# Two tokens per product in the compress stage, with positions as columns and key rows formed by VectorE

## The chip, the cores and the metric

One core of one Trainium2 chip. The metric is the device time in microseconds (us) of one execution, the median over executions of the same program. Engines are called as the profile calls them: PE is TensorE (PEld its weight loads), DVE is VectorE, ACT is ScalarE, POOL is GpSimd, SP is SyncE, whose queue starts most transfers.

## The reference

One layer of a decoder: sequence 2048, width 1024, float32. A combined projection gives queries, six groups of keys and values, gates and a convolution input; then sparse attention with three branches, a convolution, a merge, a mixture of 32 experts and a per-layer input. The change is in the first branch, where overlapping blocks of 32 tokens (one every 16, so 127 blocks) are compressed to one key and one value each, for two heads of keys (g) and for keys and values (a) with their own weights:

```python
def compress(kv_raw, pe, w1, w2):
    b, s, g, dh = kv_raw.shape
    nc = (s - CMP_BLOCK) // CMP_STRIDE + 1
    idx = np.arange(nc)[:, None] * CMP_STRIDE + np.arange(CMP_BLOCK)[None, :]
    blk = kv_raw[:, idx] + pe[None, None, :, None, :]
    blk = blk.transpose(0, 1, 3, 2, 4).reshape(b, nc, g, CMP_BLOCK * dh)
    return jax.nn.gelu(blk @ w1) @ w2
```

Here CMP_BLOCK is 32, CMP_STRIDE 16, dh 64, the hidden width 128. The first product sums over 32 x 64 = 2048 numbers for each block. The compressed keys are then normalised. Attention adds terms that depend on positions (a slope per head times the distance); the kernel gets these from extra rows of its key matrices, the "key rows".

## The kernel before

The kernel is a sequence of stages: constants, projection (`project`), `compress`, `split_keys`, `attend`, `merge`, `route`, `experts`, `combine`. Each stage has one program per engine, ordered by semaphores, and ends in a barrier of all engines (`all_engine_barrier`, line 101, in `Sems.clear`): no engine begins the next stage before all have ended this one, and nothing of a later stage is started ahead. No planner stands over `compress`; its order is the order written in the five functions of lines 497 to 585.

When `compress` begins, `K.kvT` (SBUF, 128 partitions x 2 x 2048 tokens) holds the raw keys (a = 0) and values (a = 1), transposed: partitions 0 to 63 are head g = 0, 64 to 127 head g = 1. The steps:

- SP (lines 497 to 506) loads the positions (32 tokens x 64, for a = 0 and 1), `w2`, a gain, and then the first weights `w1`. These lie in memory as 2048 x 128 per a and are brought in as (64 numbers of a token) x (32 tokens) x 128, twice: once to partitions 0 to 63 and once to 64 to 127, since the two heads lie on different partitions. That is four transfers of 1 MB.
- PE (lines 509 to 538) transposes the positions (L512). Then, for a and g, it sums 32 products in PSUM (L520): for each token l of a block, 64 rows of weights by the 127 columns l, l+16, l+32, ... of `kvT`. Behind the two heads come 32 products of one column (L527) that put the positions through the same weights. Then come the second product with `w2` (L533) and a transpose of the keys (L537).
- ACT (lines 541 to 558) copies the transposed positions out of PSUM (L543), the position result as a bias (L547), does GELU with that bias (L550, which needs a table load), copies the values (L554), squares the keys (L555) and writes `K.kcT` (L558).
- DVE (lines 561 to 572) only works in the tail: a sum of squares (L563), the normalisation (L565, L570).
- POOL (lines 575 to 585) builds masks (`make_masks`, line 182): four masks of 128x128, `m_cmp`, `has_cmp`; then, in `key_rows` (line 208), partitions 64 to 95 of `kselT`, `kwinT` and `kcT`, each by an iota and two or three passes of affine_select over it; then the block rows, partitions 96 to 127 of `kselT` (L224, L227). In the tail it does the reciprocal root (L583, L585).

The next stage, `split_keys`, begins with an ACT copy of `kselT` (L608). Prices that the prediction takes from elsewhere are those of `attend` (L853, L910, L1120), `merge` (L1343, L1395), `experts` (L1760) and `combine` (L2003).

Of the kernel before, what the change touches and what calls it, by code (L numbers as in the profile page):

```python
# [10 lines left out]
ALU = mybir.AluOpType  # L11
# [4 lines left out]
P = 128  # L16
SEQ = 2048
# [4 lines left out]
NH, NKV, HD = 8, 2, 64  # L22
# [5 lines left out]
WINDOW = 512  # L28
# [8 lines left out]
NEG = -1e30  # L37
# [143 lines left out]

def make_masks(nc, K, put):


    put(nc.gpsimd.memset(K.m_old[:, :], 0.0))
    put(nc.gpsimd.affine_select(out=K.m_old[:, :], in_=K.m_old[:, :], compare_op=ALU.is_gt, fill=NEG,
# [20 lines left out]
                                channel_multiplier=1))  # L207
    def key_rows(buf, n, base, step, ones):

        r = buf[HD:96, :, :]  # L210
        put(nc.gpsimd.iota(r, [[0, NKV], [step, n]], base=base, channel_multiplier=0,
                           allow_small_or_imprecise_dtypes=True))
        put(nc.gpsimd.affine_select(out=r, in_=r, compare_op=ALU.is_equal, fill=0.0, base=0,
                                    pattern=[[0, NKV], [0, n]], channel_multiplier=1))
        for row in range(1, 1 + ones):
            put(nc.gpsimd.affine_select(out=r, in_=r, compare_op=ALU.not_equal, fill=1.0, base=-row,
                                        pattern=[[0, NKV], [0, n]], channel_multiplier=1))
    key_rows(K.kselT, SEQ, 0, 1, 2)
    key_rows(K.kwinT, WINDOW + SEQ, -WINDOW, 1, 2)
    key_rows(K.kcT, P, CMP_BLOCK - 1, CMP_STRIDE, 1)  # L220
    put(nc.gpsimd.memset(K.kwinT[HD:HD + 1, :, 0:WINDOW], NEG))

    r = K.kselT[96:P, :, :]
# [249 lines left out]
def compress(nc, K):  # L473

    with ExitStack() as ctx:
        sb, ps = bufs(nc, ctx, "c_")
        w1 = sb("w1", [P, 2, CMP_BLOCK, CMP_HID])
        w2 = sb("w2", [P, 2, HD])
        pos, posT = sb("pos", [CMP_BLOCK, 2, HD]), sb("posT", [HD, 2, CMP_BLOCK])
        bias = sb("bias", [P, 2])  # L480
# [4 lines left out]
        H = [ps(f"H{i}", [P, 512]) for i in range(4)]  # L485
        PB = [ps(f"PB{i}", [P, 512]) for i in range(2)]
        O, T = ps("Oc", [P, 4, HD]), ps("Tc", [P, 512])
        S = Sems(nc, ctx, "c")
        s_w = [S("w1k"), S("w1v")]
        s_l, s_pt, s_pe, s_b, s_bs = S("loads"), S("posT_psum"), S("posT"), S("bias_psum"), S("bias")  # L490
        s_h, s_g, s_o, s_sq, s_ss, s_rr, s_row = (S("hid_psum"), S("hid"), S("out"), S("sq"), S("ss"), S("rr"),
# [5 lines left out]
        @block.sync  # L497
        def _(sp):
            for a in range(2):
                sp.dma_start(pos[:, a, :], K.cmp_pos[0, a]).then_inc(s_l, 16)  # L500
                sp.dma_start(w2[:, a, :], K.cmp_w2[0, a]).then_inc(s_l, 16)
            sp.dma_start(gain[:, :], K.k_norm_g[0, 0].partition_broadcast(P)).then_inc(s_l, 16)
            for a in range(2):
                src = K.cmp_w1[0, a].rearrange("(l d) h -> d l h", d=HD)
                for g in range(NKV):
                    sp.dma_start(w1[g * HD:g * HD + HD, a, :, :], src).then_inc(s_w[a], 16)

        @block.tensor
        def _(pe):
# [5 lines left out]
            for a in range(2):  # L515
                pe.wait_ge(s_w[a], 32)
                for g in range(NKV):
                    rows = slice(g * HD, g * HD + HD)
                    for l in range(CMP_BLOCK):
                        last = nc.tensor.matmul(H[2 * a + g][:, 0:NC], w1[rows, a, l, :],  # L520
                                                K.kvT[rows, a, l:l + CMP_STRIDE * (NC - 1) + 1:CMP_STRIDE],
                                                start=(l == 0), stop=(l == CMP_BLOCK - 1))
                last.then_inc(s_h, 1)
                if a == 0:
                    pe.wait_ge(s_pe, 1)
                for l in range(CMP_BLOCK):
                    last = nc.tensor.matmul(PB[a][:, 0:1], w1[0:HD, a, l, :], posT[:, a, l:l + 1],  # L527
                                            start=(l == 0), stop=(l == CMP_BLOCK - 1))
                last.then_inc(s_b, 1)
            for a in range(2):  # L530
# [10 lines left out]
        def _(act):  # L541
            act.wait_ge(s_pt, 1)
            nc.scalar.copy(posT[:, :, :].rearrange("p a l -> p (a l)"), T[0:HD, 0:2 * CMP_BLOCK])\  # L543
                .then_inc(s_pe, 1)
            for a in range(2):
                act.wait_ge(s_b, a + 1)
                nc.scalar.copy(bias[:, a:a + 1], PB[a][:, 0:1]).then_inc(s_bs, 1)  # L547
                act.wait_ge(s_bs, a + 1)
# [11 lines left out]
        @block.vector  # L560
        def _(dve):
            dve.wait_ge(s_sq, 1)
            nc.vector.tensor_reduce(ss[0:NC, :], sq[0:NC, :, :], AX, ALU.add).then_inc(s_ss, 1)  # L563
# [11 lines left out]
        def _(pool):  # L575
            c = Chain(pool, s_mk)

            def put(ins):
                c.mark(ins)
                c.sync()  # L580
            make_masks(nc, K, put)
            pool.wait_ge(s_ss, 1)
# [1531 lines left out]
```

## Time and profile before

| | us |
|---|---|
| median of 3 runs (4311.38 to 4314.0) | 4312.65 |
| the profiled execution | 4312.85 |
| its span, first to last instruction | 4311.2 |
| TensorE busy | 3914.0 (91%) |
| VectorE, ScalarE, GpSimd busy | 1654.9, 942.9, 441.5 |
| mean granted TensorE clock | 0.947 of full |

The page of the profile divides the span into 40 slices; `compress` fills most of the sixth and part of the seventh, where the granted clock is shown as 6 tenths. A full clock of 1.00 is 2.4 GHz, 0.50 is 1.2 GHz. In a timeline a line can stand for several instructions of one kind (x125): it has the start of the first, the time from there to the end of the last, and in brackets the idle time before and what ended it. In a list of groups the mean is the length of one instruction; matmuls overlap, so their spacing is shorter than that. "Issue" of a transfer and its "landing" are apart by the time that it took with all that was queued ahead.

### The profile page before, as it was taken

The numbers are of one execution on the slowest core, as the hardware profiler recorded it, in microseconds if no ns is written. First come the engines' busy times: TensorE is split into PE (matmuls) and PEld (weight loads), VectorE is DVE, ScalarE is ACT, GpSimd is POOL, SyncE is SP. The second block draws the span as 40 slices with busy tenths as digits, with TensorE's granted clock in tenths as the row PEclk, the third lists the DMA queues.
The fourth block names the chain that finished last, engine by engine and source line by source line (L and its number), as shares of the span: only waits on it lengthen the run. The fifth ranks groups of instructions, "written<-read, shape, count | busy, mean of one in ns | idle before, by whom it ended". The sixth has DMA issues, their size and how long they took to land. (4 is left out here: it accounts for less than half of the span.)

```text
span 4311.2 us, 38119 instructions
## 1 busy us (share of the span) xinstructions
PE 3914.0 (91%) x12454; PEld 2008.9 (47%) x12455; DVE 1654.9 (38%) x4251; ACT 942.9 (22%) x1824; POOL 441.5 (10%) x596
## 2 busy tenths in 40 slices
PE   6999977999999998489999999949999999999899
PEld 3555565555555554134444444434444444444344
DVE  1111103454555554676777677640000000000344
ACT  1211102444444444000111111101111111111232
POOL 1111143111112211000000000000000000000221
PEclk9999966999899998699999999969999999999899
DMA  3111125000000000401011111137746457556332
GB/s 134 52 49 44 42 53 201 10 6 8 8 6 11 11 11 8 164 31 50 32 42 50 42 38 45 39 137 282 277 161 224 161 219 282 215 196 236 124 124 92
DMA packets 178890, 421.90 MB, mean 98 GB/s; under 512 B 11733, under 2 KB 40409, under 8 KB 178808
## 3 DMA queue, kind: packets, MB, share of 16 engines
q1 hardware_dynamic: 145808, 311.96, 20.6%
q10 hardware_dynamic: 20200, 62.61, 3.8%
q0 software_dynamic: 12800, 46.27, 3.0%
q8 instruction: 46, 0.75, 0.1%
q14 instruction: 36, 0.29, 0.0%
HBM read 332.81 MB, written 88.01 MB: 98 GB/s over the span
## 5 line engine op out<-in xcount | busy, mean ns | idle before, releaser
L1432 DVE SCALAR_TENSOR_TENSOR d_conv_acc<-d_conv_in,d_conv_tapsT,d_conv_acc 128x128 f32<-128x128 f32 x2040 | 540.9, 344 | 0.0
L465 PE MATMUL a_Z<-w_proj,a_hT 128*128 128x512 f32 (+1 forms) x1280 | 506.9, 557 | 0.7 <-ACT a_hT L342 0.7
L1335 PE MATMUL d_G<-w_merge,d_hT 128*128 128x512 f32 x1024 | 449.9, 598 | 3.5 <-DMA d_hT<-hT_d 3.5
L1778 PE MATMUL e_Y<-w_down,e_hT 128*128 128x512 f32 x752 | 333.9, 597 | 33.9 <-issue 33.9
L465 PEld LDWEIGHTS a_Z<-w_proj,a_hT 128*128 128x128 f32 x1280 | 242.9, 191 | 254.0 <-issue 239.0
L1760 PE MATMUL e_G<-w_gate,e_xT 128*128 128x512 f32 x752 | 333.5, 597 | 0.9 <-DVE e_xT L1809 0.9
L1764 PE MATMUL e_U<-w_up,e_xT 128*128 128x512 f32 x752 | 330.4, 592 | 0.0
L1041 ACT ACTIVATE b_pT_ring<-b_X 128x512 f32<-128x512 f32 x412 | 244.5, 598 | 319.9 <-PE b_X L963 237.4
L1335 PEld LDWEIGHTS d_G<-w_merge,d_hT 128*128 128x128 f32 x1024 | 194.1, 192 | 236.8 <-issue 236.8
L978 PE MATMUL b_O<-b_pT_ring,vsel 128*65 128x512 f32 x544 | 276.8, 603 | 1.4 <-ACT b_pT_ring L1041 1.4
L1813 DVE TENSOR_TENSOR e_h_rows<-e_U,e_silu 128x512 f32<-128x512 f32 x47 | 32.5, 692 | 620.4 <-PE e_U L1764 620.4
L1136 DVE TENSOR_REDUCE b_max_sel<-b_X 128x1 f32<-128x512 f32 (+2 forms) x280 | 179.2, 672 | 211.9 <-PE b_X L910 150.9
L1778 PEld LDWEIGHTS e_Y<-w_down,e_hT 128*128 128x128 f32 x752 | 139.0, 190 | 201.1 <-issue 201.1
L1760 PEld LDWEIGHTS e_G<-w_gate,e_xT 128*128 128x128 f32 x752 | 143.9, 191 | 182.5 <-issue 182.5
L1764 PEld LDWEIGHTS e_U<-w_up,e_xT 128*128 128x128 f32 x752 | 142.9, 190 | 179.9 <-issue 179.9
L1961 PE MATMUL f_G<-w_ple_gate,f_h3T 128*128 128x512 f32 x512 | 224.5, 597 | 0.8 <-ACT f_h3T L1921 0.8
L1403 PE MATMUL d_X<-d_w_o,d_mixedT 128*128 128x512 f32 x512 | 223.7, 595 | 0.0
L1818 DVE COPY e_y_rows<-e_Y 128x512 f32<-128x512 f32 x47 | 32.5, 691 | 365.3 <-PE e_Y L1778 365.3
L962 PE MATMUL b_X<-b_q_high_twice,keyA 128*128 128x512 f32 x272 | 147.2, 541 | 21.3 <-ACT b_q_low_sel L1027 12.4
L910 PE MATMUL b_X<-keyB,b_q_high 128*128 128x512 f32 (+3 forms) x320 | 158.0, 554 | 0.4
L1961 PEld LDWEIGHTS f_G<-w_ple_gate,f_h3T 128*128 128x128 f32 x512 | 98.0, 192 | 124.4 <-issue 124.4
L1403 PEld LDWEIGHTS d_X<-d_w_o,d_mixedT 128*128 128x128 f32 x512 | 96.7, 191 | 116.1 <-issue 116.1
(352 smaller groups left out, 4631.2 us busy)
## 6 DMA issues: line engine op xcount, KB each, us to landing
w_gate<-in_w_exp_gate SPq DMA_DIRECT2D x32, 2048.0 KB, 11.5
w_up<-in_w_exp_up SPq DMA_DIRECT2D x32, 2048.0 KB, 16.4
w_down<-in_w_exp_down SPq DMA_DIRECT2D x32, 2048.0 KB, 22.1
y_d<-e_y_rows ACTq DMA_DIRECT2D x47, 512.0 KB, 9.1
y_d<-zero_row SPq DMA_DIRECT2D x1, 16384.0 KB, 53.6
w_proj<-in_w_in SPq DMA_DIRECT2D x4, 2048.0 KB, 15.0
a_x_rows<-in_x SPq DMA_DIRECT2D x16, 512.0 KB
hT_d<-a_hT SPq DMA_DIRECT2D x16, 512.0 KB, 2.6
```

Source lines behind the costliest of these rows:

```text
L465: last = nc.tensor.matmul(Z[n][:, 0:m], hT[:, k, :], w[:, k, o:o + m], start=(k == 0), stop=(k == KD - 1))
L910: last = nc.tensor.matmul(out, qM[p][rows, g * HPG + r0 + r, :], rhs, start=True, stop=not (tail or old))
L978: last = nc.tensor.matmul(O[br][g][0:HD + 1, :], v, PT[:, exp_of[st] % RING, :], start=st == every[0], stop=st == every[-1])
L1041: last = nc.scalar.activation(PT[:, k % RING, :], b[:, :, :].rearrange("p c k -> p (c k)"), ACT.Exp)
L1136: nc.vector.tensor_reduce(mx[br][:, h:h + m, s], src, AX, ALU.max).then_inc(s_fD, 1)
L1335: last = nc.tensor.matmul(G[b][:, :], hT[:, k, :], K.wm[half][:, k, ts(b, HALF)], start=(k == 0), stop=(k == KD - 1))
L1403: last = nc.tensor.matmul(X[b][:, :], mT[:, k, :], wo[:, k, ts(b, HALF)], start=(k == 0), stop=(k == KD - 1))
L1432: ins = nc.vector.scalar_tensor_tensor(acc[:, k, :], src, cwT[:, k, t:t + 1], acc[:, k, :], ALU.mult, ALU.add)
L1760: last = nc.tensor.matmul(G[:, :], xT[:, k, :], wg[par][:, k, :], start=(k == 0), stop=(k == KD - 1))
L1764: last = nc.tensor.matmul(U[:, :], xT[:, k, :], wu[par][:, k, :], start=(k == 0), stop=(k == KD - 1))
L1778: last = nc.tensor.matmul(Y[b][:, :], hT[:, k, :], wd[par][:, k, ts(b, 512)], start=(k == 0), stop=(k == KF - 1))
L1961: lastt = nc.tensor.matmul(G[b][:, :], hT[:, k, :], wg[:, k, ts(b, 512)], start=(k == 0), stop=(k == KD - 1))
```

## The change

- `w1` is loaded once per a, as (2 tokens x 64 numbers = 128 rows) x 16 pairs x 128: two transfers of 1 MB.
- A new buffer `kv2` holds pairs of tokens for each a and g: partitions 0 to 63 have token t, partitions 64 to 127 token t+1. It is filled with copies of `kvT`, four by ACT (g = 0) and four by DVE (g = 1). Behind the 2048 tokens it has 32 columns with the transposed positions, copied by ACT out of PSUM.
- PE sums 16 products of 128 rows and 129 columns for each a and g. Column 128 is what the position products gave; ACT copies it as the bias. Column 127 isn't used. The position products and their PSUM buffers are gone.
- POOL makes a small matrix `pick` (a memset and 7 affine_selects on 32x1), the iota of `kselT` and that of `kcT`, then the masks and block rows as before. DVE forms the key rows as position x pick column + pick column, for `kwinT` in two parts, `kselT` and `kcT`, behind two waits on POOL's iotas.

```diff
--- before.py
+++ after.py
@@ -179,9 +179,18 @@
             sp.wait_ge(s_pad, 32)
 
 
-def make_masks(nc, K, put):
-
-
+def make_masks(nc, K, put, pick, s_pos):
+
+
+    rows = pick[HD:96, :]
+    put(nc.gpsimd.memset(rows, 0.0))
+    for col, row, v in ((0, 0, 1.0), (1, 1, 1.0), (1, 2, 1.0), (2, 1, 1.0), (3, 0, NEG), (3, 1, 1.0), (3, 2, 1.0)):
+        put(nc.gpsimd.affine_select(out=rows[:, col:col + 1], in_=rows[:, col:col + 1], compare_op=ALU.not_equal,
+                                    fill=v, base=-row, pattern=[[0, 1]], channel_multiplier=1))
+    for buf, n, base, step in ((K.kselT, SEQ, 0, 1), (K.kcT, P, CMP_BLOCK - 1, CMP_STRIDE)):
+        nc.gpsimd.iota(buf[HD:96, :, :], [[0, NKV], [step, n]], base=base, channel_multiplier=0,
+                       allow_small_or_imprecise_dtypes=True).then_inc(s_pos, 1)
+        nc.gpsimd.wait_ge(s_pos, 1 + (buf is K.kcT))
     put(nc.gpsimd.memset(K.m_old[:, :], 0.0))
     put(nc.gpsimd.affine_select(out=K.m_old[:, :], in_=K.m_old[:, :], compare_op=ALU.is_gt, fill=NEG,
                                 base=0, pattern=[[1, P]], channel_multiplier=-1))
@@ -205,21 +214,6 @@
     put(nc.gpsimd.affine_select(out=K.has_cmp[:, 0:1], in_=K.has_cmp[:, 0:1], compare_op=ALU.is_ge,
                                 fill=0.0, base=-(CMP_BLOCK - 1), pattern=[[0, 1]],
                                 channel_multiplier=1))
-    def key_rows(buf, n, base, step, ones):
-
-        r = buf[HD:96, :, :]
-        put(nc.gpsimd.iota(r, [[0, NKV], [step, n]], base=base, channel_multiplier=0,
-                           allow_small_or_imprecise_dtypes=True))
-        put(nc.gpsimd.affine_select(out=r, in_=r, compare_op=ALU.is_equal, fill=0.0, base=0,
-                                    pattern=[[0, NKV], [0, n]], channel_multiplier=1))
-        for row in range(1, 1 + ones):
-            put(nc.gpsimd.affine_select(out=r, in_=r, compare_op=ALU.not_equal, fill=1.0, base=-row,
-                                        pattern=[[0, NKV], [0, n]], channel_multiplier=1))
-    key_rows(K.kselT, SEQ, 0, 1, 2)
-    key_rows(K.kwinT, WINDOW + SEQ, -WINDOW, 1, 2)
-    key_rows(K.kcT, P, CMP_BLOCK - 1, CMP_STRIDE, 1)
-    put(nc.gpsimd.memset(K.kwinT[HD:HD + 1, :, 0:WINDOW], NEG))
-
     r = K.kselT[96:P, :, :]
     put(nc.gpsimd.memset(r, 0.0))
     for g in range(NKV):
@@ -474,20 +468,23 @@
 
     with ExitStack() as ctx:
         sb, ps = bufs(nc, ctx, "c_")
-        w1 = sb("w1", [P, 2, CMP_BLOCK, CMP_HID])
+        PAIRS = CMP_BLOCK // 2
+        w1 = sb("w1", [P, 2, PAIRS, CMP_HID])
+        kv2 = sb("kv_pairs", [P, 2, NKV, SEQ + CMP_BLOCK])
+        pick = sb("row_pick", [P, 4])
         w2 = sb("w2", [P, 2, HD])
-        pos, posT = sb("pos", [CMP_BLOCK, 2, HD]), sb("posT", [HD, 2, CMP_BLOCK])
+        pos = sb("pos", [CMP_BLOCK, 2, HD])
         bias = sb("bias", [P, 2])
         hid = sb("hid", [P, 4, P])
         gain = sb("gain_c", [P, HD])
         sq, nrm, row = sb("sq_c", [P, NKV, HD]), sb("nrm_c", [P, NKV, HD]), sb("row_c", [P, NKV, HD])
         ss, ms, rr = sb("ss_c", [P, NKV]), sb("ms_c", [P, NKV]), sb("rr_c", [P, NKV])
         H = [ps(f"H{i}", [P, 512]) for i in range(4)]
-        PB = [ps(f"PB{i}", [P, 512]) for i in range(2)]
         O, T = ps("Oc", [P, 4, HD]), ps("Tc", [P, 512])
         S = Sems(nc, ctx, "c")
         s_w = [S("w1k"), S("w1v")]
-        s_l, s_pt, s_pe, s_b, s_bs = S("loads"), S("posT_psum"), S("posT"), S("bias_psum"), S("bias")
+        s_l, s_pt, s_bs = S("loads"), S("posT_psum"), S("bias")
+        s_kv, s_pos, s_row0 = [S("k_pairs"), S("v_pairs")], S("positions"), S("row_chain")
         s_h, s_g, s_o, s_sq, s_ss, s_rr, s_row = (S("hid_psum"), S("hid"), S("out"), S("sq"), S("ss"), S("rr"),
                                                   S("row"))
         s_t, s_p = S("kT"), S("pool_chain")
@@ -501,9 +498,7 @@
                 sp.dma_start(w2[:, a, :], K.cmp_w2[0, a]).then_inc(s_l, 16)
             sp.dma_start(gain[:, :], K.k_norm_g[0, 0].partition_broadcast(P)).then_inc(s_l, 16)
             for a in range(2):
-                src = K.cmp_w1[0, a].rearrange("(l d) h -> d l h", d=HD)
-                for g in range(NKV):
-                    sp.dma_start(w1[g * HD:g * HD + HD, a, :, :], src).then_inc(s_w[a], 16)
+                sp.dma_start(w1[:, a, :, :], K.cmp_w1[0, a].rearrange("(m p) h -> p m h", p=P)).then_inc(s_w[a], 16)
 
         @block.tensor
         def _(pe):
@@ -513,20 +508,14 @@
                                            K.ident[0:CMP_BLOCK, 0:CMP_BLOCK])
             last.then_inc(s_pt, 1)
             for a in range(2):
-                pe.wait_ge(s_w[a], 32)
+                pe.wait_ge(s_w[a], 16)
+                pe.wait_ge(s_kv[a], 6)
                 for g in range(NKV):
-                    rows = slice(g * HD, g * HD + HD)
-                    for l in range(CMP_BLOCK):
-                        last = nc.tensor.matmul(H[2 * a + g][:, 0:NC], w1[rows, a, l, :],
-                                                K.kvT[rows, a, l:l + CMP_STRIDE * (NC - 1) + 1:CMP_STRIDE],
-                                                start=(l == 0), stop=(l == CMP_BLOCK - 1))
+                    for m in range(PAIRS):
+                        last = nc.tensor.matmul(H[2 * a + g][:, 0:NC + 2], w1[:, a, m, :],
+                                                kv2[:, a, g, 2 * m:2 * m + CMP_STRIDE * (NC + 1) + 1:CMP_STRIDE],
+                                                start=(m == 0), stop=(m == PAIRS - 1))
                 last.then_inc(s_h, 1)
-                if a == 0:
-                    pe.wait_ge(s_pe, 1)
-                for l in range(CMP_BLOCK):
-                    last = nc.tensor.matmul(PB[a][:, 0:1], w1[0:HD, a, l, :], posT[:, a, l:l + 1],
-                                            start=(l == 0), stop=(l == CMP_BLOCK - 1))
-                last.then_inc(s_b, 1)
             for a in range(2):
                 pe.wait_ge(s_g, a + 1)
                 for g in range(NKV):
@@ -539,12 +528,22 @@
 
         @block.scalar
         def _(act):
-            act.wait_ge(s_pt, 1)
-            nc.scalar.copy(posT[:, :, :].rearrange("p a l -> p (a l)"), T[0:HD, 0:2 * CMP_BLOCK])\
-                .then_inc(s_pe, 1)
+            def pairs(a, half):
+                rows = slice(half * HD, half * HD + HD)
+                return nc.scalar.copy(kv2[rows, a, 0, 0:SEQ - half], K.kvT[0:HD, a, half:SEQ])
             for a in range(2):
-                act.wait_ge(s_b, a + 1)
-                nc.scalar.copy(bias[:, a:a + 1], PB[a][:, 0:1]).then_inc(s_bs, 1)
+                for half in range(2):
+                    pairs(a, half).then_inc(s_kv[a], 1)
+                if a == 0:
+                    act.wait_ge(s_pt, 1)
+                for half in range(2):
+                    n = CMP_BLOCK - half
+                    posT = T[0:HD, a * CMP_BLOCK + half:(a + 1) * CMP_BLOCK]
+                    nc.scalar.copy(kv2[half * HD:half * HD + HD, a, :, SEQ:SEQ + n],
+                                   posT.unsqueeze(1).to_broadcast([HD, NKV, n])).then_inc(s_kv[a], 1)
+            for a in range(2):
+                act.wait_ge(s_h, a + 1)
+                nc.scalar.copy(bias[:, a:a + 1], H[2 * a][:, NC + 1:NC + 2]).then_inc(s_bs, 1)
                 act.wait_ge(s_bs, a + 1)
                 for g in range(NKV):
                     last = nc.scalar.activation(hid[:, 2 * a + g, 0:NC], H[2 * a + g][:, 0:NC],
@@ -559,6 +558,21 @@
 
         @block.vector
         def _(dve):
+            for a in range(2):
+                for half in range(2):
+                    rows = slice(half * HD, half * HD + HD)
+                    nc.vector.tensor_copy(kv2[rows, a, 1, 0:SEQ - half], K.kvT[HD:P, a, half:SEQ]).then_inc(s_kv[a], 1)
+
+            def key_rows(buf, src, k, b):
+                return nc.vector.tensor_scalar(buf, src, k, pick[HD:96, b:b + 1], ALU.mult, ALU.add)
+            sel, win = K.kselT[HD:96, :, :], K.kwinT[HD:96, :, :]
+            dve.wait_ge(s_pos, 1)
+            key_rows(win[:, :, 0:WINDOW], sel[:, :, 0:WINDOW], 0.0, 3).then_inc(s_row0, 1)
+            key_rows(win[:, :, WINDOW:], sel, pick[HD:96, 0:1], 1)
+            dve.wait_ge(s_row0, 1)
+            key_rows(sel, sel, pick[HD:96, 0:1], 1)
+            dve.wait_ge(s_pos, 2)
+            key_rows(K.kcT[HD:96, :, :], K.kcT[HD:96, :, :], pick[HD:96, 0:1], 2)
             dve.wait_ge(s_sq, 1)
             nc.vector.tensor_reduce(ss[0:NC, :], sq[0:NC, :, :], AX, ALU.add).then_inc(s_ss, 1)
             dve.wait_ge(s_rr, 1)
@@ -578,7 +592,7 @@
             def put(ins):
                 c.mark(ins)
                 c.sync()
-            make_masks(nc, K, put)
+            make_masks(nc, K, put, pick, s_pos)
             pool.wait_ge(s_ss, 1)
             nc.gpsimd.tensor_scalar(ms[0:NC, :], ss[0:NC, :], 1.0 / HD, EPS, ALU.mult, ALU.add).then_inc(s_p, 1)
             pool.wait_ge(s_p, 1)
```

## Rows read from the trace of the kernel before

**Rows 1.** Stretches: length, busy (PE, PEld, DVE, ACT, POOL), granted clock, DMA share, GB/s
```profile
580.00:596.79 16.79, 0.31 (x2) 0.18 (x2) 0.00 (x0) 0.21 (x1) 14.88 (x16) 0.50 0.93 150
596.79:676.81 80.02, 80.02 (x384) 80.01 (x384) 0.00 (x0) 2.07 (x4) 30.04 (x12) 0.50 0.16 23
676.81:683.42 6.61, 2.56 (x10) 2.04 (x9) 0.87 (x3) 1.74 (x7) 0.92 (x2) 0.50 0.00 0
```

**Rows 2.** TensorE timeline (start, length, engine, line); its groups by shape (busy, mean ns)
```profile
596.79 26.70 PE L520 MATMUL c_H<-kvT,c_w 64*128 64x127 f32 x125 [11.34 <-DMA c_w<-in_cmp_w]
...
L520 PE MATMUL c_H<-kvT,c_w 64*128 64x127 f32 x256 | 54.7, 393 | 11.3 <-DMA c_w<-in_cmp_w 11.3
L527 PE MATMUL c_PB<-c_posT,c_w 64*128 64x1 f32 x128 | 27.6, 348 | 0.0
```

**Rows 3.** Timeline of ScalarE and VectorE in the stage and just behind it
```profile
585.49 0.21 ACT L543 COPY c_posT<-c_Tc 64x64 f32<-64x64 f32 x1 [9.47 <-PE c_Tc L512]
679.42 0.29 DVE L563 TENSOR_REDUCE c_ss_c<-c_sq_c 127x2 f32<-127x128 f32 x1 [104.88 <-ACT c_sq_c L555]
683.42 3.70 ACT L608 CAST keyB<-kselT 128x2048 fp32r<-128x2048 f32 x2 [0.80 <-PEq L101]
```

**Rows 4.** Timeline of GpSimd in the stage
```profile
580.38 0.20 POOL L185 MEMSET m_old<- 128x128 bf16 x1 [13.02 <-POOLq L101]
584.52 3.55 POOL L211 IOTA kselT<- 32x4096 f32 x1
619.93 3.51 POOL L224 MEMSET kselT<- 32x4096 f32 x1
623.58 4.38 POOL L227 TENSOR_SCALAR_AFFINE_SELECT kselT<-kselT 32x2048 f32<-32x2048 f32 x2
679.87 0.19 POOL L583 TENSOR_SCALAR c_ms_c<-c_ss_c 127x2 f32<-127x2 f32 x1 [51.92 <-DVE c_ss_c L563]
```

**Rows 5.** Timeline of TensorE, transposes at the high clock
```profile
2712.73 1.04 PE L1395 MATMUL d_T<-ident,d_h_rows 128*128 128x128 f32 x8
```

**Rows 6.** Timeline and stretch of the 66-row window scores at the low clock
```profile
717.15 0.77 PE L910 MATMUL b_X<-b_keyB_win,b_q_high 66*128 66x512 f32 x1
...
723.70:727.70 4.00, 3.78 (x21) 2.58 (x20) 2.46 (x5) 0.57 (x1) 0.00 (x0) 0.50 1.03 424
```

**Rows 7.** Two other starts from the low clock, timelines and stretches
```profile
1805.54 5.28 PE L1343 MATMUL d_Y<-d_w_attn,d_oT 128*128 128x512 f32 x8 [0.77 <-ACT d_cT L1278]
...
1808.00:1810.00 2.00, 2.00 (x5) 0.91 (x4) 2.00 (x9) 0.00 (x0) 0.00 (x0) 0.81 0.00 0
...
2894.99 10.12 PE L1760 MATMUL e_G<-w_gate,e_xT 128*128 128x512 f32 x16 [0.86 <-DVE e_xT L1809]
...
2901.00:2903.00 2.00, 2.00 (x6) 0.95 (x5) 0.00 (x0) 0.00 (x0) 0.00 (x0) 0.99 0.00 0
```

**Rows 8.** Weight loads (issue, us to landing, stretch); rate slices of the gluT store
```profile
582.26 14.08 SPq L506 DMA_DIRECT2D c_w<-in_cmp_w  x4
...
c_w<-in_cmp_w SPq DMA_DIRECT2D x1, 1024.0 KB, 8.7
...
583.70:591.00 7.30, 0.31 (x2) 0.18 (x2) 0.00 (x0) 0.21 (x1) 7.03 (x5) 0.50 1.11 186
...
GB/s 0 0 0 0 0 0 0 0 0 0 0 0 0 0 0 0 0 0 0 0 0 0 0 0 0 0 0 0 0 0 0 41 283 336 352 360 332 320 74 0
```

**Rows 9.** Groups by shape (busy, mean ns): instructions from SBUF to SBUF
```profile
L611 ACT CAST keyA<-keyB 64x2048 fp32r<-64x2048 f32 x2 | 3.7, 1896 | 0.0
...
L2003 DVE COPY f_x_keep<-f_x 128x1024 f32<-128x1024 f32 x16 | 11.1, 694 | 0.5
L618 DVE TENSOR_TENSOR keyA<-kselT,keyB 64x2048 fp32r<-64x2048 f32 x2 | 4.5, 2282 | 0.7 <-ACT keyB L608 0.7
```

**Rows 10.** Timelines where a VectorE copy met a GpSimd instruction
```profile
698.17 3.21 POOL L853 TENSOR_TENSOR b_keyA_win<-kwinT,b_keyB_win 64x1280 fp32r<-64x1280 f32 x1
698.56 2.85 DVE L1120 COPY b_q_extra<-b_q_tile 128x16 f32<-128x16 f32 x1
```

## The prediction

> **What bounds the kernel now.** I read the stretches first: the compress stage is all that the change touches. From 580 us, where its first instructions run, to 596.79 TensorE does two tiny transposes (0.31 us of 16.79). From there to 676.81 it is busy for 80.02 of 80.02 us with 384 products, at a granted clock of 0.50, the 1.2 GHz level. Then a tail of 6.61 us ends at 683.42, where the next stage's first ScalarE copy begins [rows 1]. Next I read TensorE's timeline and its groups by shape: 256 product records of 64 rows by 127 columns (L520) and 128 records of 64 rows by one column (L527). The code has 128 and 64 of them, so each float32 product is two records. All 384 fill 80.02 us, 0.208 us a record, whether they move 127 columns or one [rows 1, 2]. The weight side paces the one-column ones: both kinds load 128 columns of weights. Third, the loads: TensorE's first product waited 11.34 us for the weights [rows 2]. Last, the other engines: ScalarE does one small copy before 636 us, VectorE's first instruction of the stage is at 679.42 after 104.88 us of idling, and GpSimd works from 580.38 to 627.96 and then waits [rows 3, 4]. So the chain is: weight load, 384 products, tail. Everything before 580 and behind 683.42 is untouched and is moved as a block, since each stage ends in a barrier of all engines.
>
> **The change, part by part.**
>
> *Products.* Two tokens per product: 16 products for each of four (a, g), 64 in all, 128 records instead of 384. The position products vanish; their result comes out as column NC+1 of the same products, 129 columns for 127. At the low clock I price a record at 0.215 us, that is 0.212 us of today's (26.70 us for 125 or so records) times 129/127: 128 x 0.215 = 27.5 us. At the high clock half of 0.208 would be 0.104; the nearest rows are eight 128x128 float32 transposes in 1.04 us, which with the last one's own 0.27 us taken off is 0.110 us a record [rows 5]. I take 0.110.
>
> *Clock.* This decides 11 us. Today's 64-row products kept TensorE busy without a gap for 80 us and the clock stayed 0.50 [rows 1]. Later the 66-row products of the window scores did the same: 3.78 of 4.00 us busy and still 0.50 [rows 6]. Streams of 128-row products raise it: products of L1343 begin at 1805.54, and the stretch 1808 to 1810 has 0.81, so it rose at 1808.76, 3.2 us in; those of L1760 begin at 2894.99, and 0.99 from 2901 puts the rise at 2901.04, 6.0 us in [rows 7]. The new products have 128 rows. I expect the rise 4.7 us into them, between the two. The first half (64 records) is then 22 records in 4.7 us and 42 at 0.110, 9.3 us; the second half is 64 at 0.110, 7.0 us. Products: 16.3 us, between 15.6 (rise after 3.2 us) and 17.0 us (after 6.0).
> [...]
>
> *Start of the products.* Today two of the four 1 MB loads had to land. Now one is needed. The first is issued at 582.26, the loads' bytes flow from 583.7 at 186 GB/s, and the first landed 8.7 us after issue, at 591.0 [rows 8]. The new load has the same 2048 pieces of 512 bytes, but over 128 partitions instead of 64. The nearest row with 512-byte pieces over 128 partitions is the store of gluT: 283 to 360 GB/s in its slices [rows 8]. At 186 GB/s 1.05 MB takes 5.6 us, at 340 it takes 3.1, so the landing lies between 588.5 and 591.0. I take 588.8. The second load, behind it on the same queue, lands between 592 and 596.8, before the first half of the products ends at 598.1, so it costs nothing.
> The Trainium skill, "SBUF — State Buffer", section "Door 1: The DMA port swizzle", says that a transfer to 64 partitions reaches half of the ports and gives 196 GB/s at 1 MiB against 328 over all 128. The trace's 186 GB/s agrees with the first figure. By the second, an estimate, the load would take 3.2 us.
>
> *Pair copies.* ScalarE makes four of 64x2048 and four tiny ones, VectorE four of 64x2048. A 64x2048 copy on ScalarE took 1.90 us [rows 9]. For k: 580.0 plus 3.8, then the wait for the position transposes (their copy ran at 585.49 today [rows 3]), then two tiny copies: 586.0. For v: about 590.2. VectorE's float32 copy of 128x1024 took 0.694 us, so 2048 columns at most 1.39; without its fast mode it would be like the 2.28 us of the two-operand L618 [rows 9]. Four: 5.6 to 9.1 us, done by 589.6 at the latest, and the k pair by 584.8. All this lies under the load, with 2.8 us to spare for k; should it be gone, each us late is a us on the end.
>
> *Key rows and masks.* GpSimd today: 12 small mask instructions in 4.14 us (580.38 to 584.52, 0.345 each), key rows to 619.93, then the block rows, 3.51 and 4.38 us [rows 4]. New: 8 small ones for the picks (2.8), one iota of 3.55 with its gap (3.6), one small iota (0.4), the masks (4.1), the block rows (8.1): 19.0 us, done at 599.4. VectorE's key rows: 32x1024, twice 32x4096, 32x256. By the 0.694 us for 1024 columns at most 0.7 + 2 x 2.8 + 0.2 = 6.5 us; without the fast mode about twice that. They start when GpSimd's first iota is done, about 587, and end by 594 to 600. The products end at 605.1, so both are hidden. GpSimd is next asked 3.06 us into the tail (679.87 today), VectorE 2.6 us in. What is queued behind VectorE's two waits is the reduce of the tail alone.
> A collision costs something here: VectorE's 128x16 copy took 2.85 us and ended with GpSimd's running L853 (698.17 + 3.21) [rows 10]. If every VectorE instruction of the stage shut GpSimd out, the two would queue: 599.4 + 12.1 = 611.5, against 608.2 when GpSimd is wanted, 3.3 us late. Gaps between GpSimd's small instructions and the shorter true VectorE times take most of that off. I take 0.5, from 0 to 3.3.
> The Trainium skill, "SBUF — State Buffer", section "Who interferes with whom", says that a two-port VectorE instruction and a GpSimd one exclude each other entirely. It speaks against the change, and its result is the full queue just priced.
>
> *Tail.* 6.61 us now. Bias copy and GELU keep their place. At the high clock TensorE's few products save up to 0.6: 6.0 to 6.6, I take 6.3. The table load of GELU falls beside the second half of the products as before.
>
> *Sum.* 588.8 + 9.3 + 7.0 + 6.3 + 0.5 = 611.9 against 683.42: 71.5 us. The profiled execution took 4312.85 us (span 4311.2 and 1.65 around it); less 71.5 it is 4241.3. Its time is 0.2 above the median of the runs shown, which is nothing beside the other terms. Forecast 4241. Its own range: landing +2.2/-0.3, clock +0.7/-0.7, tail and queue +3.1/-0.8: 4239 to 4246.
>
> **The rivals.**
> *The clock stays low.* For it: it did so for 80 us here, and these are again short moving streams with a weight load each. Against it: rows 7. Products 27.5, tail 6.6: 588.8 + 27.5 + 6.6 = 622.9, gain 60.5, 4252.3.
> *The clock rises, the products don't follow.* The moving columns are read with a step of 16 elements. At the low clock that cost nothing (0.212 us for 127 columns, as 0.208 with one), but no row shows a stepped stream at the high clock. Bounds 0.104 and 0.215 us a record; at the upper one the time is the low clock's, about 4252, halfway it is 4246.
> The Trainium skill, "SBUF — State Buffer", in the note on cachelines of "Door 1", says that steps beyond a 16-byte line pay a penalty; steps of 64 bytes are such.
> *Slower: VectorE and GpSimd starve each other.* Place: the pair copies and key rows against iota and masks. Price: the 3.3 us above if each waits once; the stage gets no shorter only if GpSimd's 19 us of work are stretched past 679.87, more than fivefold. The row of 2.85 us shows one tiny instruction stretched that far, but by a wait for one instruction, which isn't repeated for long ones. 4313 or above.
> *The change doesn't do what it says.* If the pair copies, not the weights, come last (a ScalarE copy that needs a table, a slow VectorE copy), the start slips from 588.8 to some 592: 4244 to 4245.
>
> **How the numbers follow.** Forecast (high clock, hidden copies) 0.70; clock stays low 0.12; products don't follow, wholly or half, 0.10; late start 0.05; slower 0.02; a change that can't be told from none 0.01. Measurement tells 0.2% (8.6 us) from no change. Every case but the last two gains more than 55 us: faster 0.97. The range reaches from 4238, just below the forecast's own, over the low-clock case with a late load or queue, to 4255.
>
> **What would show each step.** Granted clock 0.50 at the first products and 1.00 some 3 to 6 us later; the products as 128 records of 128 rows, 0.11 us apart; first product at 588 to 591 released by the weight load, not by a copy; GpSimd done by 600 to 609 and the tail's GpSimd instruction released by VectorE's reduce; VectorE's 64x2048 copies at 1.2 to 1.4 us; next stage's first copy 6 to 7 us behind the last product. It would be wrong if the clock stayed 0.50, if a stretch behind the stage changed its own length by more than 3 us, or if the number of expert blocks changed through rounding.

## The result and the profile after

The changed kernel takes 4264.04 us (median of 4 runs, 4263.65 to 4267.13), the kernel before 4312.07 beside it (4311.38 to 4314.0): a ratio of 0.9889, interval 0.9872 to 0.9907. It is 48 us faster. The forecast was a gain of 71.5 us, a time of 4241 and a range from 4238 to 4255: the prediction was wrong.

The profiled execution took 4267.13 us (span 4265.5). Against [rows 1] its stage shrank from 103.44 us (579.98, SP's first instruction, to 683.42) to 43.79 (580.70 to 624.49): 59.65 us, where 71.5 were forecast. The stage began 0.72 us later. And the rest of the kernel, from the next stage's first ScalarE copy to the end of the span, grew from 3627.8 to 3641.0 us: 13.2 us that the forecast had at nothing. Together 59.65 - 0.72 - 13.2 = 45.7, the distance of the two profiled executions.

First the stretches of the changed kernel (length; busy PE, PEld, DVE, ACT, POOL; granted clock; DMA share; GB/s): the stage in its three parts, then slices around the start of the products.

```profile
580.70:589.88 9.18, 0.31 (x2) 0.18 (x2) 4.89 (x4) 7.82 (x6) 7.69 (x9) 0.50 0.61 159
589.88:618.23 28.35, 28.34 (x129) 26.89 (x130) 5.89 (x4) 2.65 (x7) 16.26 (x17) 0.93 0.10 27
618.23:624.49 6.26, 1.70 (x10) 1.13 (x8) 0.87 (x3) 1.75 (x7) 0.91 (x2) 0.75 0.00 0
588.00:592.00 4.00, 2.12 (x9) 2.12 (x10) 1.27 (x2) 2.44 (x4) 3.72 (x4) 0.50 1.04 287
592.00:596.00 4.00, 4.00 (x20) 3.88 (x20) 4.00 (x2) 0.00 (x0) 3.94 (x2) 0.75 0.15 42
596.00:600.00 4.00, 4.00 (x20) 3.76 (x19) 0.62 (x2) 0.00 (x0) 3.06 (x11) 1.00 0.00 0
```

The clock does rise: 0.75 is half of 0.50 and half of 1.00, so it rose at 594.0, 4.1 us into the products. But the count of records doesn't follow: 9 in the first 2.12 us at 0.50, 20 in the 4 us with the rise, 20 in the 4 us at 1.00 (a record that lies across the edge of a slice counts in both). TensorE is busy throughout, at twice the clock, and gets no further.

The timeline of the changed kernel answers to [rows 2 to 4]; lines of the view that the reading doesn't need are left out.

```profile
580.72 3.82 ACT L533 COPY c_kv_pairs<-kvT 64x2048 f32<-64x2048 f32 x2 [4.17 <-PEq L101]
580.75 4.99 DVE L564 COPY c_kv_pairs<-kvT 64x2048 f32<-64x2048 f32 x4 [5.70 <-PEq L101]
582.17 4.90 POOL L188 TENSOR_SCALAR_AFFINE_SELECT c_row_pick<-c_row_pick 32x1 f32<-32x1 f32 x7
587.14 3.55 POOL L191 IOTA kselT<- 32x4096 f32 x1
589.88 28.52 PE L515 MATMUL c_H<-c_kv_pairs,c_w 128*128 128x129 f32 x128 [4.13 <-DMA c_w<-in_cmp_w]
590.73 3.24 DVE L567 TENSOR_SCALAR kwinT<-kselT,c_row_pick 32x1024 f32<-32x1024 f32 x2 [4.99 <-POOL kselT L191]
591.95 2.17 POOL L195 TENSOR_SCALAR_AFFINE_SELECT m_old<-m_old 128x128 bf16<-128x128 bf16 x1 [0.15 <-POOL m_old L194]
593.89 2.40 DVE L567 TENSOR_SCALAR kselT<-kselT,c_row_pick 32x4096 f32<-32x4096 f32 x1
594.18 2.26 POOL L198 MEMSET m_causal<- 128x128 bf16 x1
...
603.32 4.39 POOL L221 TENSOR_SCALAR_AFFINE_SELECT kselT<-kselT 32x2048 f32<-32x2048 f32 x2
618.23 0.57 PE L522 MATMUL c_Oc<-c_w,c_hid 128*127 128x64 f32 x4
620.93 0.19 POOL L597 TENSOR_SCALAR c_ms_c<-c_ss_c 127x2 f32<-127x2 f32 x1 [13.23 <-DVE c_ss_c L577]
624.49 3.70 ACT L622 CAST keyB<-kselT 128x2048 fp32r<-128x2048 f32 x2 [0.81 <-PEq L101]
```

The 128 records fill 28.35 us, from 589.88 to the next product at 618.23: 0.2215 us a record, where [rows 1, 2] had 0.208 and the forecast 0.110. The first product was released by the weight load, GpSimd was done at 607.7 and waited 13.2 us for VectorE.

Behind the stage the same instructions run as before. The whole rest, first of the kernel before and then of the changed one (columns as above):

```profile
683.42:4311.20 3627.78, 3295.87 (x10523) 1654.33 (x10523) 1569.20 (x4069) 836.82 (x1506) 324.06 (x446) 0.95 0.29 105
```

```profile
624.49:4265.50 3641.01, 3302.81 (x10522) 1660.66 (x10523) 1569.21 (x4069) 837.14 (x1506) 324.12 (x446) 0.95 0.29 105
```

VectorE, ScalarE and GpSimd have the same busy time to 0.4 us; only TensorE's grew, by 6.9 us. The two digits of the mean clock don't tell the two apart, the stretches do. The first that differs begins some 160 us behind the next stage's first copy; first the kernel before, then the changed one.

```profile
845.00:849.00 4.00, 1.51 (x13) 1.33 (x13) 2.79 (x9) 0.81 (x2) 1.00 (x1) 1.00 0.00 0
843.00:859.00 16.00, 12.32 (x65) 7.92 (x64) 6.26 (x17) 5.80 (x10) 2.92 (x2) 1.00 0.00 0
```

```profile
786.00:790.00 4.00, 1.49 (x8) 1.02 (x7) 3.82 (x11) 0.02 (x1) 2.04 (x1) 0.82 0.00 0
788.00:792.00 4.00, 2.94 (x13) 2.55 (x14) 1.89 (x5) 1.17 (x2) 0.04 (x1) 0.57 0.00 0
792.00:796.00 4.00, 3.41 (x17) 2.75 (x16) 0.69 (x1) 0.55 (x1) 0.00 (x0) 0.50 0.00 0
786.00:806.00 20.00, 16.78 (x58) 11.31 (x58) 5.71 (x16) 5.35 (x10) 2.04 (x1) 0.66 0.00 0
```

In both kernels TensorE has just waited 2.5 us for VectorE and was busy for 1.5 of 4 us. In the kernel before the clock stays at 1.00; in the changed one it falls to 0.50 at 788.6, near the end of that wait, and stays there for 13.7 us. The wait, and the next group of products, which shows the price (start, length), before and after:

```profile
847.04 0.63 PE L922 MATMUL b_X<-ident,b_p_cmp 128*128 128x128 f32 x4 [2.52 <-DVE b_p_cmp L1127]
...
848.58 1.94 PE L928 MATMUL b_X<-vc,b_p_cmpT 128*128 128x64 f32 x16
```

```profile
789.06 2.17 PE L936 MATMUL b_X<-ident,b_p_cmp 128*128 128x128 f32 x8 [2.51 <-DVE b_p_cmp L1141]
791.02 3.54 PE L942 MATMUL b_X<-vc,b_p_cmpT 128*128 128x64 f32 x16
```

The ScalarE instructions of this stretch, matched one by one, started 58.0 us earlier than in the kernel before until then, and 52.7 us earlier behind the low stretch. A shorter fall of 3.4 us follows 37 us behind the first, and takes the lead to 51.2. The 5.5 us to the final 45.7 are lost further on.

### The profile page after: what moved, and what is told of

The parts are those of the page before. It is cut to its first block and busy times, and to the rows that moved or that the text cites. A ratio compares the mean times of both kernels' runs of the same rounds, so it can differ in the third digit from the quotient of the medians.

```text
span 4265.5 us, 37623 instructions
## 1 busy us (share of the span) xinstructions
PE 3868.2 (91%) x12197; PEld 1961.5 (46%) x12199; DVE 1665.7 (39%) x4259; ACT 951.4 (22%) x1831; POOL 420.5 (10%) x594
```

## The experiments

Two questions were put: what sets the 0.2215 us a record, and why the rest got longer. Theory 1 on the first: the step of 16 elements between the columns that a product reads. Theory 2: two operands of 128 float32 rows each are that slow whatever the step. On the rest, theory 1: short idle stretches of later stages now fall otherwise against the moments at which the clock changes. Theory 2: something that the changed stage leaves behind. A kernel named without a number of runs ran once.

**contig.** Only the pairs that start at an even token are kept, and the columns of one product lie side by side.

```diff
-        kv2 = sb("kv_pairs", [P, 2, NKV, SEQ + CMP_BLOCK])
+        kv2 = sb("kv_pairs", [P, 2, NKV, 8, P + 2])
...
-                                                kv2[:, a, g, 2 * m:2 * m + CMP_STRIDE * (NC + 1) + 1:CMP_STRIDE],
+                                                kv2[:, a, g, m % 8, m // 8:m // 8 + NC + 2],
```

> The changed kernel with another layout of the pairs: the 129 columns of a product lie side by side instead of 16 elements apart (only even pairs are kept, so the copies are half as long). Theory 1, the step of the moving columns paces the products at the high clock: records 0.11 us apart once the clock has risen, products 16 to 17 us instead of 28.35, stage 12 us shorter, total 4252, give or take 6 for how later stretches fall against the clock. Theory 2, two 128-row operands (weights and columns) cannot be taken in at once, so each record pays for both: spacing stays 0.22, total 4264.

4247.28 us (4 runs, 4238.71 to 4249.78), ratio to the kernel before 0.9841, 0.982 to 0.9861. Its TensorE timeline:

```profile
589.60 16.24 PE L515 MATMUL c_H<-c_kv_pairs,c_w 128*128 128x129 f32 x128 [4.42 <-DMA c_w<-in_cmp_w]
605.68 0.55 PE L522 MATMUL c_Oc<-c_w,c_hid 128*127 128x64 f32 x4
```

The products fill 16.1 us for 28.35, and its slices show what the clock gives (columns as above):

```profile
588.00:592.00 4.00, 2.40 (x11) 2.40 (x12) 2.72 (x2) 2.03 (x5) 3.72 (x4) 0.50 1.02 280
592.00:596.00 4.00, 4.00 (x33) 4.00 (x33) 3.17 (x3) 0.00 (x0) 3.59 (x5) 0.86 0.04 9
596.00:600.00 4.00, 4.00 (x39) 4.00 (x38) 0.00 (x0) 1.25 (x2) 3.40 (x8) 1.00 0.00 0
```

39 records in 4 us at 1.00, where the changed kernel has 20. The rows, the number of columns and the weights are the same, so the step was the limit, and theory 2 has fallen. Products and total came out as expected.

**steps.** One step for each group of 32 records: 8, 4, 2 and 1 elements.

```diff
+        STEP = ((8, 4), (2, 1))
...
+                    st = STEP[a][g]
+                    k = m % 8
+                    o = (k // st) * st * (P + 2) + (k % st) + (m // 8) * st
+                    return kv2[:, a, g, o:o + st * (NC + 1) + 1:st]
```

> The contig kernel with a step of its own in each of the four groups of 16 products: 8 elements, 4, 2 and 1 (32, 16, 8 and 4 bytes), each group on a source line of its own. Read are the spacings per line at the high clock. Theory 1 (the step paces): 0.22 at 8 as at 16, 0.11 at 1, and a fall somewhere between; by the Trainium skill's note on 16-byte lines (SBUF - State Buffer, Door 1) 2 is as fast as 1 and 4 is slow. Theory 2: 0.22 in all four.

4250.17 us. The timeline of its products, in the order 8, 4, 2, 1:

```profile
589.61 7.88 PE L529 MATMUL c_H<-c_kv_pairs,c_w 128*128 128x129 f32 x32 [4.26 <-DMA c_w<-in_cmp_w]
597.31 7.55 PE L531 MATMUL c_H<-c_kv_pairs,c_w 128*128 128x129 f32 x32
604.68 3.88 PE L534 MATMUL c_H<-c_kv_pairs,c_w 128*128 128x129 f32 x32
608.40 3.73 PE L536 MATMUL c_H<-c_kv_pairs,c_w 128*128 128x129 f32 x32
611.97 0.55 PE L541 MATMUL c_Oc<-c_w,c_hid 128*127 128x64 f32 x4
```

From start to start a record takes 0.230 us at a step of 4 (7.37 / 32), 0.116 at 2 (3.72 / 32) and 0.112 at 1 (3.57 / 32). The group with step 8 spans the rise of the clock; its last records, all at the high clock, are

```profile
594.02 3.47 PE L529 MATMUL c_H<-c_kv_pairs,c_w 128*128 128x129 f32 x14
```

that is 3.29 us to the next group for 14 records, 0.235 each. So the price is a doubling, and it comes whole between 2 and 4 elements, 8 and 16 bytes of step.
The Trainium skill, "SBUF — State Buffer", section "Door 1: The DMA port swizzle", has in its note on cachelines that two accesses should fall into each line of 16 bytes to get the full rate. This trace agrees: float32 elements with a step of 2 do so and cost 0.116 us, with a step of 4 they don't and cost 0.230. The same note counts steps up to 4 float32 elements as free; for these products a step of 4 is not, and the measurement decides.

**half_rows.** contig with 64 rows for 128: half of each sum over the token's numbers is left out.

```diff
-                        last = nc.tensor.matmul(H[2 * a + g][:, 0:NC + 2], w1[:, a, m, :],
-                                                kv2[:, a, g, m % 8, m // 8:m // 8 + NC + 2],
+                        last = nc.tensor.matmul(H[2 * a + g][:, 0:NC + 2], w1[0:HD, a, m, :],
+                                                kv2[0:HD, a, g, m % 8, m // 8:m // 8 + NC + 2],
```

> The contig kernel whose products use only rows 0 to 63 of weights and pairs (half of the sum is left out). As many records, columns and weight columns as contig. Theory 1, the number of rows decides whether the clock rises: it stays 0.50 through the products, spacing 0.21, products 27 us. Theory 2, a busy TensorE is enough and the step of 16 kept it low before: rises 3 to 6 us in, spacing 0.11, products 16 us.

Its total, 4283.17 us, holds one block of experts more, since other data are routed; only the stage is compared. Timeline, then stretches:

```profile
589.50 27.88 PE L515 MATMUL c_H<-c_kv_pairs,c_w 64*128 64x129 f32 x128 [4.35 <-DMA c_w<-in_cmp_w]
```

```profile
590.00:600.00 10.00, 10.00 (x49) 10.00 (x48) 5.14 (x4) 0.05 (x1) 8.85 (x13) 0.50 0.20 54
600.00:610.00 10.00, 10.00 (x48) 10.00 (x48) 0.00 (x0) 2.07 (x4) 5.94 (x3) 0.50 0.00 0
```

Busy for 20 of 20 us, and still 0.50. Nothing but the rows of the products differs from contig, so they decide here whether the clock rises: the records take 27.9 us with 64 rows and 16.2 with 128. Numbers of rows between 66 and 128 were not run.

**The rest: a copy of 1.14 us.** At the end of the stage ScalarE copies 128x1144 once (d1) or twice (d2) in buffers no longer needed, in the changed kernel (shown) and in the kernel before (there within `w1`). This puts 1.1 or 2.2 us of work ahead of all that follows and touches nothing else.

```diff
+            for _ in range(1):
+                nc.scalar.copy(kv2[:, 0, 0, 0:1144], kv2[:, 1, 0, 0:1144])
```

> The changed kernel with one more ScalarE copy (128x1144, 1.1 us) at the very end of the compress stage, on nobody's input: all that follows starts 1.1 us later and is otherwise the same. Theory 1, what follows got 10 to 13 us longer because its short idle stretches fall otherwise against the moments at which the clock is set: its length, from the next stage's first copy to the end (3641.0 in the profiled run of the changed kernel, 3627.8 before), changes by several us, in either direction. Theory 2, the longer rest comes from what the stage leaves behind (other buffers, other data): length 3637 to 3641 again, total 4265.

> The kernel before with one ScalarE copy (128x1144, 1.1 us) added at the very end of its compress stage, on nobody's input: all that follows starts 1.1 us later and is otherwise the same. Theory 1, how the later stages fall against the moments at which the clock can change sets their length: the kernel before was in a good place (rest 3627.8 us), so the shift costs more than itself: rest 3634 to 3641, total 4319 to 4325, with an extra low-clock stretch about 164 us behind the next stage's first copy. Theory 2, a longer rest belongs to the changed stage (what it leaves in buffers): rest 3628, total 1.1 above the kernel before.

> As before_d1 with two such copies, 1.7 to 2.2 us. Theory 1: rest 3634 to 3641, total 4319 to 4326. Theory 2: rest 3628, total 2 above the kernel before.

> The changed kernel with two such copies, 1.7 to 2.2 us. Its products still have their step of 16. Theory 1: the extra low-clock stretches behind the stage move or go; if the place is the one that the kernel before and the steps kernel had, the rest is 3628 to 3631 and the total falls to 4254 to 4256 in spite of the added work; at other places 3634 to 3641. Theory 2: rest 3637 to 3641, total 2 above the changed kernel.

The kernel before with one copy: 4323.04 us (10 runs, 4312.25 to 4325.78) beside 4316.21 (13 runs, 4309.48 to 4324.42) without it, ratio 1.001, 1.0 to 1.0021: 1.1 us of work and a median 6.8 us higher, between runs that overlap. In its profile the rest took 3637.3 us (4322.7 less 685.38), as theory 1 expected, and the low clock lies in the stretch where the kernel before had 1.00. ScalarE's first copy of the next stage, and the slices 164 us behind it:

```profile
685.38 3.70 ACT L610 CAST keyB<-kselT 128x2048 fp32r<-128x2048 f32 x2 [0.80 <-PEq L101]
```

```profile
849.00:853.00 4.00, 3.05 (x14) 2.66 (x14) 1.78 (x5) 1.17 (x2) 0.00 (x0) 0.57 0.00 0
853.00:857.00 4.00, 3.30 (x16) 2.65 (x16) 0.69 (x1) 0.57 (x1) 0.00 (x0) 0.50 0.00 0
```

With two copies it took 4327.36, just above the 4319 to 4326 expected, and the low stretches lie in the same places. Of these four kernels the two made from the changed one gave 4261.7 (one copy) and 4265.01 (two), with the low stretch in both and rests of 3634.3 and 3638.4 us: the good place hoped for was not met in those single runs. But the old stage followed by the new stage's low stretches refutes theory 2: nothing that the change leaves behind is needed for them.

**best.** contig, with the position loads and then the weights ahead of all other loads.

```diff
+        s_pl = S("pos_loaded")
...
-                sp.dma_start(pos[:, a, :], K.cmp_pos[0, a]).then_inc(s_l, 16)
+                sp.dma_start(pos[:, a, :], K.cmp_pos[0, a]).then_inc(s_pl, 16)
+            for a in range(2):
+                sp.dma_start(w1[:, a, :, :], K.cmp_w1[0, a].rearrange("(m p) h -> p m h", p=P)).then_inc(s_w[a], 16)
...
-            pe.wait_ge(s_l, 80)
+            pe.wait_ge(s_pl, 32)
...
+            pe.wait_ge(s_l, 48)
```

> The contig kernel with the two position loads and then the weights issued first, w2 and the gain behind them, with a semaphore of their own. If the products' start follows the landing of the first weights: 1.2 to 1.5 us earlier, at 588.2 instead of 589.6, products 16.3 us as in contig, stage 1.3 us shorter. The total is 4240 to 4250: this 1.3 us is less than what the place against the clock does. Rival: the k pairs (ready at 585.7 in contig) or the second load then come last and nothing is gained.

The products start at 588.50, and the stage takes 30.69 us against contig's 31.80, but the kernel 4254.04 (4 runs, 4243.23 to 4255.25; ratio 0.9846, 0.9825 to 0.9867), above the 4240 to 4250 expected. The low stretch behind the stage is there in its profile, and its rest is 3640.2 us. A gain of 1.1 us can't be told under a rest that varies by 10 us and more.

**The same kernels once more,** with more runs, and the copies again.

> The changed kernel as it is, timed more often beside the kernel before on one chip. The stage is 58.9 us shorter by the traces. If the 10 to 13 us that the rest was longer come only from how it fell against the clock, the two kernels scatter over the same width (some 15 us) and over many runs their medians or means lie about 59 us apart, between 54 and 62. If the changed kernel always falls badly, or loses elsewhere, they stay 46 to 51 apart.

> The contig kernel as it is, in the same session. Its stage is 12.6 us shorter than that of the changed kernel by the traces (611.88 against 624.49 for the next stage's first copy). Over many runs it should lie 10 to 15 us below the changed kernel and 66 to 75 below the kernel before.

> The changed kernel with the one added copy (1.1 us), timed more often. Open is why the changed kernel always came out with the long rest (ten runs within 4262.6 and 4267.1) while the kernel before and contig scatter over 10 to 16 us. By the traces the moments of clock changes lie, seen from the stage's start, within about half of their spacing; the stage's length then decides on which side most runs fall, and the changed stage has a bad length. If so, an added 1.1 us brings some runs to the good side: they scatter, and some lie 5 us or more below the changed kernel's lowest, at 4254 to 4258, in spite of the added work. If the loss belongs to the changed stage itself: 4264 to 4266, closely together.

> The same with two added copies (about 2 us). If the stage's length decides: further to the good side than with one, most runs below 4262, the lowest at 4254 to 4258. If the loss belongs to the changed stage itself: 4265 to 4268, closely together.

| kernel | median us (runs) | lowest to highest | ratio, interval | rest in the profiled run |
|---|---|---|---|---|
| after_again | 4262.91 (4) | 4262.59 to 4263.84 | 0.9887, 0.9872 to 0.9902 | 3637.6 |
| contig_again | 4242.18 (5) | 4239.76 to 4248.98 | 0.9843, 0.9828 to 0.9858 | 3629.8 |
| after_d1_again | 4260.62 (4) | 4256.03 to 4263.74 | 0.9878, 0.9861 to 0.9894 | 3629.9 |
| after_d2_again | 4257.98 (3) | 4256.34 to 4259.95 | 0.9869, 0.985 to 0.9889 | 3631.6 |

The kernel before took 4310.07 (9 runs, 4307.59 to 4321.6) on the chip of the first two and 4315.72 (7 runs, 4309.32 to 4316.62) on that of the last two. One further execution of after_d2_again took 6884.86 us at a mean clock of 0.554; it is left aside, unexplained. The changed kernel was expected to scatter like the kernel before and to end some 59 us below it, if only the place against the clock counts. It did neither: its 8 runs of two sessions (one expectation says ten) lie within 4262.59 to 4267.13, 47 to 48 us below, as was expected for a kernel that always falls badly. contig_again lies 67.9 us below the kernel before, as expected, and 20.7 below the changed one, more than the 10 to 15 expected.

With the copies some runs are short in spite of the added work, as was expected if the stage's length decides: two of four runs with one copy, and all three with two, lie below the lowest run of the changed kernel, on a chip where the kernel before was slower. That the copy is the cause is not shown: the changed kernel itself did not run on that chip, the single runs above were 4261.7 and 4265.01, and the intervals of the three ratios overlap. The profile says what a short run looks like (one copy; ScalarE, then stretches):

```profile
624.53 3.70 ACT L624 CAST keyB<-kselT 128x2048 fp32r<-128x2048 f32 x2 [0.81 <-PEq L101]
```

```profile
788.00:792.00 4.00, 3.33 (x28) 2.78 (x27) 1.37 (x3) 1.35 (x3) 0.00 (x0) 1.00 0.00 0
786.00:806.00 20.00, 16.98 (x75) 10.58 (x76) 7.90 (x19) 7.61 (x13) 0.83 (x1) 1.00 0.00 0
```

The next stage begins at 624.5 as in the changed kernel (this execution had come to the stage 1.0 us earlier), the clock is 1.00 where that had 0.66, and TensorE gets 75 records done in these 20 us for 58. The rest took 3629.9 us, 11.1 less than in the changed kernel's profile.

Two profiles of one program say the most. The changed kernel with one copy had the low stretch in its first profile (rest 3634.3 us) and not in this one (3629.9). contig's two profiles have rests of 3636.2 us (4248.1 less 611.88) and 3629.8; a low stretch of 6.8 us lies at that place in both, so theirs differ further on. So no edit is needed to get a longer or shorter rest: it also varies from one execution to the next.

## Why the prediction was wrong, step by step

*The record at the high clock* is the term that failed. It was set at 0.110 us, from 128x128 transposes that read their columns side by side [rows 5]; it is 0.2215, and the products took 28.35 us for 16.3: 12.05 us. With the columns side by side (contig) they take 16.1, from a rise 3.5 us in (0.86 in the slice 592 to 596), so the rest of that step's working held: 16.3 us. The rival "the clock rises, the products don't follow" was the case, at its upper bound; it had 0.10. At the low clock the step could not be seen: one record every 0.212 us with a step of 16 elements and 0.208 with one column [rows 1, 2]. That equality was read as the step being free. It only said that the low clock's own pace was slower than, or about as slow as, the step's. Taken alone this rival gives about 4253 us, inside the stated range; only with the next step does the time leave it.

*"Everything behind 683.42 is moved as a block"* is the other step that failed. The rest grew by 13.2 us in the profiled execution. What grew is TensorE's time at the low clock: the low stretch 164 us behind the next stage's first copy is there where the rest is long and, of the profiles told here, missing in the short rests of the kernel before and of one execution with the added copy. That it doesn't belong to the changed stage is shown: the old stage has it too when 1.1 us is added, and the new stage with one copy has it in one profile and not in the other. What makes an execution fall one way or the other is not shown, since nothing set the place of the stage against the moments of the clock, nor why the changed kernel has the stretch in both of its profiles and a long time in all 8 runs. A length of the new stage that happens to fit would do it, and is only argued. Runs without a profile can only be estimated: the distance of the medians, 48, is less than what the stage gives by 59.65 - 0.72 - 48 = 10.9.

The other terms:
- *Clock*: it rose 4.1 us into the products, forecast 4.7 and between 3.2 and 6.0. That 128 rows for 64 bring it is shown by contig and half_rows. That the rise then gained nothing is the first point.
- *Start of the products*: 589.88, released by the weights, forecast 588.8. Of the 1.1 us, 0.72 came with the stage's own later begin; 0.36 is the load.
- *Pair copies*: VectorE's 1.25 us each (forecast at most 1.39), ScalarE's 1.91 (1.90). Hidden, as forecast.
- *Key rows and masks*: VectorE's 2.4 us for 32x4096 (at most 2.8), done at 596.6; GpSimd done at 607.7, in the forecast 599.4 to 611.5. Needed at 620.93, so hidden; with contig's shorter products it ended at 606.3 and was needed at 608.38, still hidden by 2 us. The 0.5 us allowed for the queue was not needed.
- *Tail*: 6.26 us, forecast 6.3.
- *The forecast's own range*: its terms add up to 2.2 + 0.7 + 3.1 = 6.0 us above 4241, so 4247 and not 4246; the stated range was wider.

So the stage's gain: 71.5 - 12.05 - 0.36 + 0.5 + 0.04 = 59.6, the 59.65 read. The time: 4241.35 + 11.85 + 0.72 + 13.2 = 4267.1, the profiled execution.

Where the gain went is thus settled for the stage: 12 us lie in the step of the moving columns, and contig, which gets them back, has the lowest times here, with medians of 4242 and 4247 us, 63 and 68 us below the kernel before beside it.

## What to carry to other kernels

When a product is to become faster by the clock, ask again what else feeds it: a second limit that is no slower than the low clock's own pace doesn't show in a profile at that clock, and here it set the time once the clock had doubled. Lay the moving columns side by side, or two by two, when they are copied anyway: contig writes half as many elements as the change. And in a kernel whose clock falls in short idle stretches everything behind an edit can change by more than the edit is worth (here by 6 us between two profiles of contig, and by 16 us over the runs of the kernel before), so an edit's worth is read from its own stage, and a total from several runs.

## What the hardware showed that was not expected

- The price of the step is one doubling between 2 and 4 float32 elements (0.116 and 0.230 us), with nothing more at 8 (0.235) or 16 (0.2215).
- ScalarE's copies have such a step too: 64x1024 read with a step of 16 elements took 1.92 us (contig), as long as 64x2048 side by side, 1.91. In the kernel steps, where it reads two or eight elements with a step of 2 before each longer step, the mean is 1.07.
- Work of 1 or 2 us is lost in what the clock does: with one or two copies of 1.14 us the last two kernels stood 55 and 58 us below the kernel before on their chip, the changed kernel without them 47 and 48 us on its own, with ratios that don't tell them apart. The same copy put the kernel before 7 us higher in the median, with runs that overlap.
- GpSimd's small instructions stretch beside VectorE: while VectorE formed 32x4096 key rows at 2.40 us each, a select on 128x128 (L195) took 2.17 us and a memset (L198) 2.26, where their like took 0.29 and 0.20 us. The Trainium skill, "SBUF — State Buffer", section "Who interferes with whom", says that a VectorE instruction in a two-port mode and one of GpSimd exclude each other for their whole length; this trace agrees, and it cost nothing here, since GpSimd had 13.2 us to spare.
